# SSD scan: D on the diagonal of the decayed scores by GpSimd, and one z buffer

### Which function is being tuned?

```python
lmat = jnp.exp(jnp.where(causal[:, :, None], seg, -jnp.inf))
scores = jnp.einsum('bcihn,bcjhn->bcijh', C_c, B_c) * lmat
y = (jnp.einsum('bcijh,bcjhp->bcihp', scores, xdt)
     + jnp.einsum('bcihn,bchpn->bcihp', C_c, h_prev) * jnp.exp(acum)[..., None])
...
ssd_l = xs_l * ssd_D[:, None]
for d in range(N_DIR):
    ...
    ssd_l = ssd_l + o(yl)
...
v = (y.reshape(bsz, n, SSD_DINNER) * jax.nn.silu(z)).astype(jnp.float32)
v = v.reshape(bsz, n, SSD_GROUPS, SSD_DINNER // SSD_GROUPS)
v = v * lax.rsqrt(jnp.mean(v * v, axis=-1, keepdims=True) + EPS)
```

### What does the change do?

ScalarE makes, once, D times the identity for each of the 16 heads (eight at a time, `d_diagonals`), and GpSimd adds it to each pair of masked scores (`add_d`). TensorE's products of scaled x with the identity and VectorE's scalings of x go. TensorE now waits for GpSimd's addition (`w_ready`), ScalarE for VectorE's mask (`w_masked`). z has one buffer in place of two, each load after the first waits until the chunk before is multiplied, and GpSimd's clearing and squaring are placed between the additions.

```diff
+        def d_part(hp):
+            return dI[hp // 2][:, hp % 2 * 256:hp % 2 * 256 + 256] if hp < 4 else dI[2][:, (hp - 4) * 256:(hp - 3) * 256]
+        def w_part(hp):
+            return wmat[hp % 4 // 2][:, hp % 2 * 2 * P:(hp % 2 * 2 + 2) * P]
...
-                sp_.dma_start(v3(zc[ci % 2], KB), src).then_inc(z_loaded[ci % 2], 16)
+                if ci:
+                    sp_.wait_ge(y_taken, 2 * ci)
+                sp_.dma_start(v3(zc, KB), src).then_inc(z_loaded, 16)
...
             load_z(0)
-            load_z(1)
...
             for q in range(4):
                 load_dt(0, q)
-            sp_.wait_ge(y_taken, 2)
+            load_z(1)
             load_z(2)
-            sp_.wait_ge(y_taken, 4)
-            load_z(3)
             store_mixed()
...
                 load_dt(1, q)
                 load_d32(1, q)
+            load_z(3)
...
-                    if b % 4 == 0:
-                        pe.wait_ge(xd_ready, 2 * ci + gr + 1)
-                    for h, dst in heads:
-                        pe.matmul(dst, xd[gr][:, h % 8 * 64:(h % 8 + 1) * 64], const("ident"), start=True, stop=False)
                     need(w_ready)
                     for h, dst in heads:
-                        wm = pe.matmul(..., start=False, stop=False)
+                        wm = pe.matmul(..., start=True, stop=False)
...
+            def d_diagonals(gr):
+                for h in range(8 * gr, 8 * gr + 8):
+                    dst = d_part(h // 2)[:, h % 2 * P:(h % 2 + 1) * P]
+                    ins = act.activation(dst, const("ident"), ACT.Identity, scale=vc("ssdD", h, 1))
+                ins.then_inc(d_ready, 1)
+            d_diagonals(0)
             act.wait_ge(fq_ready, 1)
...
-                    need(w_ready, 1, lag=2)
+                    need(w_masked, 1, lag=2)
...
+                    if (ci, hp) == (0, 1):
+                        d_diagonals(1)
...
-            def scaled_x(ci, gr):
-                ...
-                dve.tensor_tensor(xd[gr]..., xtm..., scal4(vc("ssdD", 8 * gr, 8), 64), ALU.mult).then_inc(xd_ready, 1)
...
-                    dve.tensor_tensor(w2, w2, b4(stb[:, gr * P:(gr + 1) * P], 2), ALU.mult).then_inc(w_ready, 1)
-                    if hp == 2:
-                        scaled_x(ci, 1)
+                    dve.tensor_tensor(w2, w2, b4(stb[:, gr * P:(gr + 1) * P], 2), ALU.mult).then_inc(w_masked, 1)
...
+            def add_d(ci, hp):
+                if ci == 0 and hp % 4 == 0:
+                    pool.wait_ge(d_ready, d_ready_0 + hp // 4 + 1)
+                pool.wait_ge(w_masked, KB * ci + hp + 1)
+                pool.tensor_tensor(w_part(hp), w_part(hp), d_part(hp), ALU.add).then_inc(w_ready, 1)
...
+            for ci in range(4):
+                for hp in range(KB):
+                    add_d(ci, hp)
+                    if ci and hp == 2:
+                        y_square(ci - 1, 1)
+                    if hp == 6:
+                        y_square(ci, 0)
+                    if (ci, hp) in ((1, 3), (1, 4)):
+                        if hp == 3:
+                            pool.wait_ge(gates_full, 4)
+                        zeros(DB1[2 * hp - 6:2 * hp - 4], db_zeroed)
+                    if ci == 2 and 3 <= hp < 5:
+                        if hp == 3:
+                            pool.wait_ge(inv_done[2], 65)
+                        zeros(DT1[2 * hp - 6:2 * hp - 4], zeroed)
+            y_square(3, 1)
```

### What does the profiler show before the change?

How to read it: one execution, slowest core, us unless ns; L and a number is a source line. 1 busy time by engine, 2 the same in 40 slices (tenths; PEclk the granted TensorE clock), 3 DMA queues, 4 the chain that set the end, 5 groups by cost and what they waited for, 6 DMA issues and landing times.

```text
span 2455.9 us, 31012 instructions
## 1 busy us (share of the span) xinstructions
PE 2298.3 (94%) x12406; PEld 1834.7 (75%) x12406; DVE 1348.0 (55%) x2090; ACT 971.0 (40%) x1585; POOL 173.3 (7%) x132
## 2 busy tenths in 40 slices
PE   3899899999999989999998999999999899999997
PEld 2788787765787768888876568888888657888885
DVE  8566687786686345433455644444454564434445
ACT  3445465433425532332454544222234364322222
POOL 0000000001200100000133010000011302000002
PEclk8989999985999999999999999999999999999998
DMA  6223424641455222322231112232223202222222
GB/s 248 103 95 120 178 97 154 194 132 43 139 152 189 76 81 95 100 97 95 96 101 55 41 44 94 95 100 97 94 95 102 68 2 70 97 99 95 95 100 80
DMA packets 117616, 252.27 MB, mean 103 GB/s; under 512 B 45088, under 2 KB 49952, under 8 KB 116704
## 3 DMA queue, kind: packets, MB, share of 16 engines
q1 hardware_dynamic: 108320, 234.02, 28.7%
q10 hardware_dynamic: 9152, 16.26, 2.0%
HBM read 225.07 MB, written 25.17 MB: 102 GB/s over the span
## 4 chain that ended last, share of the span: by engine, by line
PE 79%; DVE 8%; ACT 5%; DMA 3%; issue 3%; SPq 1%; POOL 0%; ACTq 0%; DVEq 0%
PE bank L1351 19%; PE bank L1353 18%; PE bank L1352 18%; PE bank L989 4%; PE bank L1232 2%; DVE cacc L2170 2%; DMA raw<-in_s_qkvx 1%; PE bank L1513 1%; PE bank L1502 1%; PE bank L988 1%; DMA modw<-in_w_mod 1%; PE bank L1084 1%; PE bank L1086 1%; PE bank L1085 1%; PE bank L1220 1%
## 5 line engine op out<-in xcount | busy, mean ns | idle before, releaser
L1823 ACT ACTIVATE whi<-raw 128x1024 fp32r<-128x1024 f32 (+1 forms) x268 | 278.7, 1041 | 925.2 <-PE bank L1353 917.9
L1351 PE MATMUL bank<-ahi,whi 128*128 128x512 f32 x1152 | 453.4, 394 | 9.8 <-DVE alo L2607 6.9
L1352 PE MATMUL bank<-alo,whi 128*128 128x512 f32 x1152 | 449.5, 390 | 0.0
L1353 PE MATMUL bank<-ahi,wlo 128*128 128x512 f32 x1152 | 449.2, 390 | 0.0
L2493 DVE TENSOR_TENSOR wlo<-raw,whi 128x1024 fp32r<-128x1024 f32 (+1 forms) x268 | 327.5, 1222 | 139.5 <-ACT whi L1823 139.1
L1351 PE MATMUL bank<-bhi,whi 128*128 128x512 f32 x736 | 286.6, 389 | 0.0
L1353 PE MATMUL bank<-bhi,wlo 128*128 128x512 f32 x736 | 286.3, 389 | 0.0
L1352 PE MATMUL bank<-blo,whi 128*128 128x512 f32 x736 | 286.3, 389 | 0.0
L1351 PEld LDWEIGHTS bank<-ahi,whi 128*128 128x128 f32 x1152 | 217.2, 189 | 60.7 <-issue 11.3
L1352 PEld LDWEIGHTS bank<-alo,whi 128*128 128x128 f32 x1152 | 217.1, 188 | 45.7 <-issue 1.4
L1353 PEld LDWEIGHTS bank<-ahi,wlo 128*128 128x128 f32 x1152 | 217.0, 188 | 45.4
(11 more groups left out here) (433 smaller groups left out, 3684.4 us busy)
## 6 DMA issues: line engine op xcount, KB each, us to landing
raw<-in_s_gu SPq DMA_DIRECT2D x88, 512.0 KB, 3.3
raw<-in_s_qkvx SPq DMA_DIRECT2D x34, 512.0 KB, 4.6
late_modw<-in_w_mod SPq DMA_DIRECT2D x32, 512.0 KB, 3.8
raw<-in_s_up SPq DMA_DIRECT2D x32, 512.0 KB, 3.3
raw<-in_s_down SPq DMA_DIRECT2D x32, 512.0 KB, 3.2
raw<-in_s_dn SPq DMA_DIRECT2D x32, 512.0 KB, 3.3
raw<-in_s_win SPq DMA_DIRECT2D x24, 512.0 KB, 3.3
raw<-in_s_zg SPq DMA_DIRECT2D x16, 512.0 KB, 3.7
```

The lines of the kernel that those rows point to most:

```text
L1351: pe.matmul(out, w_hi, x_hi, start=start, stop=False)
L1352: pe.matmul(out, w_hi, x_lo, start=False, stop=False)
L1353: return pe.matmul(out, w_lo, x_hi, start=False, stop=stop)
L1823: act.activation(whi[u % 2][:, 0:width[u + 2] * P], raw[u % 2][:, 0:width[u + 2] * P], ACT.Identity).then_inc(hi_ready, 1)
```

### How fast was the old version?

| | before |
|---|---|
| median of three runs, us | 2462.7 |
| profiled execution, its own time, us | 2457.67 |
| its span, us | 2455.9 |
| TensorE matmul busy | 2298.3 us, 94% |
| VectorE busy | 1348.0 us, 55% |
| ScalarE busy | 971.0 us, 40% |
| GpSimd busy | 173.3 us, 7% |
| mean granted TensorE clock | 0.967 |

### What happened to the run time?

The edit cost 0.57% of the run time.

The kernel after took 2474.53 us (median of 4 runs, 2472.76 to 2478.06), the kernel before 2461.12 us beside it: slower by 13.4 us, ratio 1.0057, 95% interval 1.0045 to 1.0070.

What follows compares the result with a forecast made beforehand. TensorE and VectorE were taken to share the limit in the scan's four chunks. Chunks three and four gain 3.8 and 3 us, one and two lose 2 and 3.2, the start 1: about 1 us gained or nothing, 2460 us, range 2452 to 2470.

Steps and rivals of the forecast that it cites:

- the 3 us of the fourth chunk: Fourth chunk of the SSD scan: a gain of 3 us, beside 3.8 us in the third.
- the 2 us of the first: First chunk of the scan, where VectorE is nearly full: a loss of 2 us.
- 8 pairs give back 3.8 us of TensorE in a chunk: Scan chunks: four matmul records removed per pair of heads, 0.48 us each pair, free 3.8 us of TensorE a chunk.
- Where TensorE is the limit, the addition only lengthens a chain that is two pairs deep: Scan chunks limited by TensorE, such as the third: GpSimd's addition lengthens the chain, with no time charged for it.
- VectorE apparently stands still while GpSimd works: Scan chunks: eight additions of 0.57 us may cost VectorE 4.6 us a chunk, 3.2 us net of the scalings.
- The start, 1 us lost to ScalarE's first diagonals: Start of the scan: ScalarE's eight first diagonals, about 2 us, delay it by perhaps 1 us.
- The rival that the forecast named,: Additions stop VectorE wholly, TensorE waits in the last two chunks; four chunks lose about 2 us each: 2470 us; slower 0.27.

### Why was the prediction wrong?

The main cause of the loss is GpSimd's addition for each pair of heads. With TensorE's products put back as discarded filler the kernel took 2475.97 us with the additions and 2460.29 us without them, as fast as before the change; without that filler the two were 2474.53 and 2464.48 us. The greater part, about 11 us, is there only when TensorE has to wait for the addition.

The forecast was 2460 us, 2452 to 2470, as a balance of about 7 us gained and 6 us lost; measured were 2474.53 us against 2461.12. (The terms as written come to 0.6 us gained, which from 2462.7 us is 2462; the 3 us of the fourth chunk and the 2 us of the first were given without a working.)

- *The gain, "8 pairs give back 3.8 us of TensorE in a chunk", is the step that failed first.* It took the start-to-start time of four matmul records, 0.48 us, for time that comes free. With the change the third chunk kept its length (32.4 and 32.3 us), and the fourth grew from 21.8 to 27.4 us. With the additions taken out, so that only the products differ, even the fastest execution without them took 30.4 and 21.8 us in these chunks, against 30.4 and 23.0 with the same number of useless ones: nothing and 1.2 us, where 3.8 and 3 were forecast. The freed time went into waiting: TensorE waited 12.5 us for the masked scores in place of 6.7. In the medians the products even earned something: 2464.48 us without them and 2460.29 us with useless ones, at a median granted clock of 0.962 and 0.968. TensorE with less to do was granted the full clock for less of the time. The page "TensorE: Matmul & The Clock Gate" of the Trainium skill (section "What's actually happening") has the rule: "the default state is throttled, and activity releases the throttle." The two runs agree in direction, by 0.006 of the whole span's clock. That the clock is what made these 4 us isn't shown: with the additions in place the same filler raised it from 0.958 to 0.965 in the profiled executions and took no time off (2474.53 and 2475.97 us).
- *"Where TensorE is the limit, the addition only lengthens a chain that is two pairs deep": wrong, and the costliest step, since it set the wait at nothing.* With the additions made aside, on data that nobody waits for, and the filler in place, the kernel took 2464.89 us; with TensorE waiting for them 2475.97: about 11 us. TensorE's waits for the masked scores were 6.2 us in 7 cases in the one and 16.3 us in 17 in the other. (The 17.4 us of the kernel after, against 4.7 before the change, are in part the missing products', as the 12.5 us above show.) That the depth of two pairs covers the addition was argued from order, not from the slack between a mask's end and the product that reads it; in the second chunk of the timeline before that was 0.08 us, and 0.98 us with the addition between.
- *"VectorE apparently stands still while GpSimd works": mechanism right, price too high.* One addition took 0.77 us on average, not the estimated 0.57, but not every one met a VectorE operation that it could hold: in the kernel after 23 of 32 did. The additions made aside cost VectorE 10.4 us of busy time over four chunks, 0.33 us each where 0.57 was charged. In time this was 4.6 us at equal products, against the 9.2 us that the forecast charged to the first two chunks before the scalings are taken off. The one error, a wait set at nothing, was in part offset by this one.
- *The start, 1 us lost to ScalarE's first diagonals:* near. From the first chunk's first product to TensorE's first exponents it was 3.7 us before and 5.0 after. In sum the diagonals, the single z buffer, GpSimd's new order and the scalings saved made no difference against the kernel before (ratio 0.9993, 0.9983 to 1.0004), with the filler in and the additions out. That the z buffer's load fits in was right: no multiplication by z waited for it.
- *The rival that the forecast named,* additions that stop VectorE and reach TensorE in the last two chunks, with 2470 us, was the right kind of loss, and 4.5 us too low. It charged about 2 us to each of the four chunks; the profiled ones grew by 5.9, 3.0, -0.1 and 5.6 us.

What stays open: whether hold and place in the chain more than add. Without the filler, the additions aside stood 7.0 us over the kernel before, a GpSimd clearing of 0.86 us in the chain with no hold on VectorE 6.5 us, neither of the two 4.1 us, and both 13.4 us; the intervals are too wide to tell 5.3 from 9.3 us. With the filler in place a clearing in the chain was not run, so the 11 us hold what the wait costs by itself and what it costs only together with the hold. Open, too, is how much of the 4 us that the useless products gained is the clock's.

### What carries over to other kernels?

An operation moved to an idle engine isn't free when it stands between two others that already hand over with little slack: read the time from the producer's end to the consumer's start, and where that time is near zero expect the consumer to start later by the new operation and a second hand-over (here 0.98 us in place of 0.08). Not all of this becomes time: 32 additions of 0.77 us cost about 11 us by their place in the chain. When GpSimd is to work beside VectorE, look in the trace before for one moment where both run; what VectorE lost there is a bound for each new operation and not its price (the additions, 24.6 us in all, took 10.4 us of VectorE here). And before counting removed TensorE work as a gain, ask what TensorE waits for next; time freed ahead of a wait can go into the wait. Where the granted clock of the stretch moves between its two levels, fewer products went with more time here.

### What did the runs show of the hardware?

Products whose results are thrown away made the kernel without additions faster: 2464.48 to 2460.29 us, with 128 more matmul records; with the additions in place they did not (2474.53 and 2475.97 us). Without products and additions single runs of one kernel spread from 2457.45 us at a granted clock of 0.967 to 2471.47 us at 0.960. GpSimd's clearings left VectorE alone (0.45 us for a product of 0.42), while its two-input additions nearly doubled a VectorE operation with two SBUF inputs that met one (0.42 to 0.83 us), and that operation ended about 0.3 us after GpSimd did.
